# First projection of a decoder layer: weight tiles by blocks of input channels instead of by group

## The diff under test

A tile now holds two blocks of input channels for all four groups, so tile i and quarter i of the input belong together, and the four groups' sums grow side by side in four PSUM banks. Tiles and quarters are issued in turn, each pair's tile first. ScalarE and VectorE split tile 1 behind the first quarter, tile 2 behind the second, and tile 3 behind the last. ScalarE's squares come after all of these splits. The four sums are complete together, after the fourth tile.

```diff
-    x_d = nc.dram_tensor("xT", [P, KT, T], F32, kind="ExternalInput").ap()
+    x_d = nc.dram_tensor("xT", [KT // 2, P, 2, T], F32, kind="ExternalInput").ap()
...
             for n in range(N_END):
                 s, before = slot_of(n)
-                if n == 1:
-
-                    for i in range(4):
-                        x_part(i)
-                elif n in (2, 3, 4):
-
-                    sp.wait_ge(x_in[n - 1], 16)
+                if n in (2, 3):
+
+                    sp.wait_ge(x_in[n - 2], 16)
+                elif n in (4, 5):
+                    sp.wait_ge(x_in[n - 2], 16)
...
                 sp.dma_start(slots[s][:, :], w_d[n]).then_inc(slot_in[s], 16)
+                if n < KT // 2:
+                    x_part(n)
...
                 a.activation(hT_h[:, k, :], xT[:, k, :], ACT.Identity, scale=vec[:, V_AGAIN + k:V_AGAIN + k + 1]).then_inc(hT_h_done, 1)
-            high(1)
+                if k in (1, 3):
+                    high(k // 2 + 1)
+            high(3)
...
             for k in range(KT):
                 a.activation(sq[:, k, :], xT[:, k, :], ACT.Square).then_inc(sq_done, 1)
-                if k == 3:
-                    high(2)
-            highs(3, i_ks + 1)
+            high(i_ks)
...
-            lows(1, 2)
+                if k in (1, 3):
+                    lows(k // 2 + 1)
+            lows(3)
...
                 v_.tensor_tensor(sq[:, 0:n, :], sq[:, 0:n, :], sq[:, n:2 * n, :], ALU.add).then_inc(sq_added, 1)
-            lows(3)
...
             for g in range(GROUPS):
 
-                dve.wait_ge(split_used, g + 1)
+                dve.wait_ge(split_used, GROUPS)
...
+            def project_blocks(i):
+
+
+                s = parts(N_KCVC + i)
+                for kk in range(2):
+                    k = 2 * i + kk
+                    pe.wait_ge(hT_done, k + 1)
+                    for g in range(GROUPS):
+                        c = slice((GROUPS * kk + g) * P, (GROUPS * kk + g + 1) * P)
+                        t_.matmul(bank[g][:, :], wh[:, s, c], hT_h[:, k, :], start=(k == 0), stop=False)
+                        t_.matmul(bank[g][:, :], wl[:, s, c], hT_h[:, k, :], start=False, stop=False)
+                        m = t_.matmul(bank[g][:, :], wh[:, s, c], hT_l[:, k, :], start=False, stop=(k == KT - 1))
+                m.then_inc(split_used, 1)
...
             for g in range(GROUPS):
-                project(N_KCVC + g, bank[g])
+                project_blocks(g)
```

More of the change, by code:

```diff
@@ L371, in x_part @@
             def x_part(i):
-                sp.dma_start(xT[:, 2 * i:2 * i + 2, :], x_d[:, 2 * i:2 * i + 2, :]).then_inc(x_in[i], 16)
+                sp.dma_start(xT[:, 2 * i:2 * i + 2, :], x_d[i]).then_inc(x_in[i], 16)
             for n in range(N_END):
                 s, before = slot_of(n)
-                if n == 1:
-                    for i in range(4):
-                        x_part(i)
-                elif n in (2, 3, 4):
-                    sp.wait_ge(x_in[n - 1], 16)
+                if n in (2, 3):
+                    sp.wait_ge(x_in[n - 2], 16)
+                elif n in (4, 5):
+                    sp.wait_ge(x_in[n - 2], 16)
                 if before in SPLIT:
@@ L894, in parts, with project @@
                 return split_index(n) % SPLIT_RING
-            def project(n, dst, between=None):
+            def project(n, dst):
                 s = parts(n)
                 for k in range(KT):
-                    if between:
-                        between(k)
                     c = slice(k * P, (k + 1) * P)
-                    if n == N_KCVC:
-                        pe.wait_ge(hT_done, k + 1)
                     t_.matmul(dst[:, :], wh[:, s, c], hT_h[:, k, :], start=(k == 0), stop=False)
@@ L1239, in pair @@
         return cols(w, c, c + HD)
-    tiles = [cols(w_in, COL_KC + HD * g, COL_VC + HD * g) for g in range(GROUPS)]
+    kcvc = np.stack([cols(w_in, COL_KC + HD * g, COL_VC + HD * g) for g in range(GROUPS)], axis=2)
+    tiles = [kcvc[:, 2 * i:2 * i + 2] for i in range(KT // 2)]
     tiles += list(np.concatenate([w_in[:, :, HD * h:HD * h + HD] for h in heads], axis=2))
@@ L1283 @@
         window = padded[OWN * c:OWN * c + T]
-        in_maps.append({**shared, "xT": np.ascontiguousarray(window.reshape(T, KT, P).transpose(2, 1, 0)),
+        in_maps.append({**shared, "xT": np.ascontiguousarray(window.reshape(T, KT // 2, 2, P).transpose(1, 3, 2, 0)),
                         "x_own": np.ascontiguousarray(window[T - OWN:].reshape(OWN, 2, DH).transpose(1, 0, 2).reshape(P, DH)),
```

## The program it belongs to

```python
def rmsnorm(x, g):
    xf = x.astype(jnp.float32)
    y = xf * lax.rsqrt(jnp.mean(xf * xf, axis=-1, keepdims=True) + NORM_EPS)
    return (y * g.astype(jnp.float32)).astype(x.dtype)

def nsa_mixer(h, w_in, cmp_pos, cmp_w1, cmp_w2, w_out):
    splits = [Q_DIM + i * NSA_KV_DIM for i in range(7)]
    q, kc, vc, ks, vs, kw, vw, gate_logit = jnp.split(h @ w_in, splits, axis=-1)
    ...
    k_cmp = compress(kc, cmp_pos[0], cmp_w1[0], cmp_w2[0])
    v_cmp = compress(vc, cmp_pos[1], cmp_w1[1], cmp_w2[1]).astype(f32)
    ...
    o = gc[..., 0:1] * o_cmp + gc[..., 1:2] * o_sel + gc[..., 2:3] * o_win
    return o @ w_out

x = x + nsa_mixer(rmsnorm(x, attn_norm), ...)
x = x + conv_glu_mlp(rmsnorm(x, mlp_norm), ...)
return rmsnorm(x, final_norm)
```

## Where the time went without the edit

| | before |
|---|---|
| median of 3 runs | 256.92 us |
| the profiled execution's own time | 256.68 us |
| its span on the profiled core | 254.8 us |
| PE busy | 239.4 us (94%) |
| DVE busy | 98.4 us |
| ACT busy | 68.6 us |
| DMA moved | 57.93 MB, mean 227 GB/s |
| L905, L906, L907 matmuls (all split projections), idle ahead | 26.8, 25.9, 25.9 us; 3.7 us |

### Its profile

One profiled execution on the slowest core, in us unless ns is written; L12 is line 12 of the kernel. 1 busy time (PEld: TensorE's weight loads), 2 busy tenths in 40 slices (PEclk: granted clock), 3 DMA queues, 4 the chain that ended last, 5 costly groups with the idle time before them and its releaser, 6 DMA issues.

```text
span 254.8 us, 3714 instructions; the slowest of 8 cores (251.0 to 254.8 us)
## 1 busy us (share of the span) xinstructions
PE 239.4 (94%) x1477; PEld 141.5 (56%) x1477; DVE 98.4 (39%) x248; ACT 68.6 (27%) x131; POOL 57.0 (22%) x111
## 2 busy tenths in 40 slices
PE   8679999999999999997959999999999999999991
PEld 8458873678888887664749643432333323253330
DVE  3463619313543101465486310200436262558002
ACT  3459012183212113655323310101020303032001
POOL 3001060005950000226580000010505051452000
PEclk9889999979999999999997999999999999999998
DMA  7999970699834202999995000699999999999921
GB/s 172 269 306 316 319 290 3 148 303 319 285 97 149 87 0 74 259 313 325 331 330 185 0 3 0 177 272 349 314 313 366 321 334 334 305 310 329 347 101 41
DMA packets 16577, 57.93 MB, mean 227 GB/s; under 512 B 1840, under 2 KB 2480, under 8 KB 16560
## 3 DMA queue, kind: packets, MB, share of 16 engines
q1 hardware_dynamic: 15840, 56.50, 69.6%
q10 hardware_dynamic: 720, 1.20, 1.6%
HBM read 57.43 MB, written 0.26 MB: 226 GB/s over the span
## 4 chain that ended last, share of the span: by engine, by line
PE 59%; issue 20%; POOL 7%; DMA 5%; DVE 4%; ACT 2%; SPq 1%; POOLq 0%; DVEq 0%
PE bank L1061 9%; POOL conv L473 7%; PE bank L905 6%; PE bank L915 6%; PE bank L907 5%; PE bank L906 5%; DMA slot<-weights 5%; PE bank L1088 5%; PE bank L1162 4%; PE bank L990 3%; PE bank L1107 3%; PE bank L1015 3%; PE bank L922 3%; PE bank L1177 1%; SPq L372 1%
## 5 line engine op out<-in xcount | busy, mean ns | idle before, releaser
L1162 PE MATMUL bank<-slot,hT 128*64 128x512 f32 (+1 forms) x192 | 40.7, 563 | 0.0
L905 PE MATMUL bank<-hT_h,wh 128*128 128x512 f32 x64 | 26.8, 419 | 3.7 <-DVE hT_l L679 2.3
L473 POOL TENSOR_SCALAR conv<-uT,vec 128x64 f32<-128x64 f32 x44 | 18.6, 441 | 44.0 <-ACT uT L522 44.0
L907 PE MATMUL bank<-hT_l,wh 128*128 128x512 f32 x64 | 25.9, 405 | 0.0
L906 PE MATMUL bank<-hT_h,wl 128*128 128x512 f32 x64 | 25.9, 405 | 0.0
L1162 PEld LDWEIGHTS bank<-slot,hT 128*64 128x64 f32 x192 | 12.6, 136 | 23.1 <-issue 22.2
L515 ACT ACTIVATE wh<-slot 128x1024 fp32r<-128x1024 f32 x12 | 12.7, 1056 | 45.0 <-DMA slot<-weights 25.3
L862 DVE SCALAR_TENSOR_TENSOR conv<-uT,vec,conv 128x64 f32<-128x64 f32 x88 | 21.1, 282 | 8.8 <-POOL conv L473 3.7
L666 DVE TENSOR_TENSOR wl<-slot,wh 128x1024 fp32r<-128x1024 f32 x12 | 15.6, 1303 | 21.7 <-ACT wh L515 21.7
L738 DVE CUSTOM_DVE_ANT_0 prob<-bank,bias 128x512 f32<-128x512 f32 (+1 forms) x17 | 11.1, 688 | 26.6 <-PE bank L990 24.0
L1177 PE MATMUL bank<-slot,hT2h 128*32 128x512 f32 (+1 forms) x192 | 20.1, 560 | 0.0
(11 more groups left out here) (173 smaller groups left out, 314.5 us busy)
## 6 DMA issues: line engine op xcount, KB each, us to landing
slot<-weights SPq DMA_DIRECT2D x102, 512.0 KB, 12.6
xT_s<-xT SPq DMA_DIRECT2D x4, 512.0 KB, 9.7
tab<-positions ACTq DMA_DIRECT2D x1, 673.5 KB, 11.3
x<-x_own SPq DMA_DIRECT2D x1, 256.0 KB, 7.9
fgain<-final_gain SPq DMA_DIRECT2D x1, 256.0 KB, 13.2
out<-result SPq DMA_DIRECT2D x1, 256.0 KB, 2.0
wg<-w_gate ACTq DMA_DIRECT2D x1, 192.0 KB, 8.3
w2k<-w_k ACTq DMA_DIRECT2D x1, 128.0 KB, 12.8
```

Of the source, the lines that this page charges most:

```text
L473: g_.tensor_scalar(conv[:, c % 2, side, b, :], uT[:, c % 2, side, b, HALO:Q], vec[:, V_TAP + 2 * 2 * FT + m:V_TAP + 2 * 2 * FT + m + 1], v ...
L905: t_.matmul(dst[:, :], wh[:, s, c], hT_h[:, k, :], start=(k == 0), stop=False)
L907: m = t_.matmul(dst[:, :], wh[:, s, c], hT_l[:, k, :], start=False, stop=(k == KT - 1))
L1162: t_.matmul(bank[c % 2][OWN * z:OWN * z + OWN, 0:w], hT2[:, k, :], side(k, z), start=(k == 0), stop=(k == KT - 1))
```

## Forecast, written ahead of the run

TensorE was taken to set the pace: about 3 us gained at the front returns as a gap ahead of the sums, summing to 0 us; 0.6 us added for later transfers sharing bandwidth gave 257.5 us, range 255.3 to 260.0.

## Timing with the edit

Change in run time: +1.6%.

| | before | changed |
|---|---|---|
| median | 256.37 us (255.0 to 257.19, 4 runs) | 260.21 us (259.09 to 260.81, 4 runs) |
| ratio to before, 95% interval | | 1.0155 [1.0127, 1.0184] |
| profiled execution: its own time, its slowest core's span | 256.68, 254.8 us | 260.66, 258.9 us |
| median over the 8 cores: TensorE starts the product with the diagonal, behind the fourth tile | 36.29 us | 40.73 us |

The change makes the kernel slower by 1.55% (the interval leaves out 1), about 4 us. The page of the changed kernel (busy tenths and granted clock in 40 slices of 6.5 us) has the place already: a hole in PE in slice 5 and a granted clock of 0.5 in slice 6.

A forecast was written before the change was run, and what follows sets the result against it.

The forecast's parts named there:

- Early waits removed: TensorE's projection start: with early waits gone, three tiles at 5.7 us each are through at about 27 us, some 3 us earlier.
- A gap ahead of the sums of squares eats the gain: TensorE after the third tile: a gap of about 3 us ahead of the sums, whose start stays unmoved; sum 0 us.
- When the last quarter lands: Last input quarter, behind all four weight tiles: 4.31 MB in at about 17.9 us, against 14.30 us before; 0.6 us added for later transfers.
- From landing to the end of the additions: VectorE's additions begin 7.9 us after the last quarter, at 25.8 us, and end 4.28 us later, at 30.1 us.
- Sums and fourth tile "as before": TensorE behind the gap: 1.2 us of sums and 5.7 us of projection, the same as in the kernel before.
- the way in which it might end slower: Last quarter landing at 19.5 us and TensorE's clock dropping behind the new gap: about 259.5 us; chance of slower 0.34.
- The rest moves with TensorE: Stages after the diagonal product: they hang on TensorE and move with it, adding nothing of their own.

## Afterwards

### Why the prediction missed

The main cause of the slower time: TensorE waits for the squares' additions between the third and the fourth tile, because all of ScalarE's squares now come behind the last input quarter, and it loses half its clock behind that wait. Both are in the trace of the changed kernel, on its slowest core: 3.22 us of waiting, then 2.3 us for the sums instead of 1.2, and 7.7 us for the fourth tile instead of 5.7. With TensorE's sums moved behind the fourth tile and the product with the diagonal behind the query projection, and ScalarE and VectorE left late, the time fell from 260.21 us (1.0155 of the kernel before) to 254.13 us (0.9939); with six of the eight squares taken as soon as their quarters were there, it fell to 255.82 us (1.0007).

I had forecast 257.5 us (255.3 to 260.0), with no change beyond 0.5% as the likeliest; it was 260.21 us. Point by point:

- **Early waits removed.** Right, though the slowest core gained less by it: three tiles in a row from the first products were to be through at 27 us, 3 us earlier than before. TensorE starts at 10.85 us (the forecast kept 9.94) and then goes through three tiles without a wait, by 29.0 us; a low clock at 12 to 15 us (0.67 in the stretch from 10 to 15 us) took the rest. In the median over the cores it is through at 27.1 us. Before, the second tile's split held it until 18.99 us.
- **A gap ahead of the sums of squares eats the gain.** Right as a mechanism: the sums need all of the input, and the last quarter now comes behind all four weight tiles. 3.22 us against about 3 foretold.
- **When the last quarter lands.** Mis-sized: 17.9 us forecast, 20.19 us measured on the slowest core, 19.73 us in the median of the cores. The estimate took the old rates and only the 4.31 MB that had to be there. The rates are not where it missed on most cores: added up from the trace, 4.31 MB had moved by 17.4 us in the median (by 19.0 us on the slowest core). But at the landing itself 4.4 to 4.9 MB had moved, 0.44 MB too much in the median, nearly all of tiles issued behind the last quarter: about 1.5 us at some 300 GB/s, by my estimate, where I had added 0.6 us. Without SyncE's waits for earlier quarters between the transfers it was 4.80 MB and 18.24 us in the median; four traces with the waits have 18.15 to 19.73 us, so what the waits do to the landing is not shown. In the Trainium skill, "DMA: Bandwidth & Descriptors", section "Queues, rings and completion order", completion is said not to be in issue order for one issuing engine. The trace does not show this, as SyncE's first nine transfers landed in the order of their issue on all eight cores; it shows that a later one takes bandwidth before an earlier one is through.
- **From landing to the end of the additions.** Right: 7.9 us forecast to the start of the additions, 27.83 - 20.19 = 7.6 us measured; the additions took 4.28 us in both kernels.
- **Sums and fourth tile "as before".** This is the step that failed most. I had written 1.2 + 5.7 us, and put the falling clock only into the way in which it might end slower, at 259.5 us; less 1.6 us there for a later landing, that leaves the clock about 1 us. It took 2.3 + 7.7 us, 3.1 us more, and all eight cores of the trace fell to the low clock there, at a price of 1.7 to 3.9 us each. The kernel before had shown the event: matmuls stretched from 0.39 to 0.63 us behind the wait at 9.94 us on the slowest core, and on two others of the eight at the same place. A new wait of 3 us of the same engine should have had the full price of the low clock in the sum, and not only in the way to end slower.
- **The rest moves with TensorE.** Right: from the start of the next split projection, 38 of the 48 cores in the six traces need 201.1 to 201.5 us to their end, whether they get there at 47 us or at 57; seven need 199.7 us, and three, all in the kernel before, 202.5 to 202.8 us.

The sum, mended, for the slowest cores: 2.3 us later sums (32.26 against 30.00 us by the timeline) and 3.1 us by the clock give 5.4 us, of which 5.26 us are left at the next split projection, less 1.16 us for a clock drop that the kernel before had at 50 to 55 us and this one has not: 4.1 us, the difference of the spans. Why that later drop stays away was not tried.

### What to carry to other kernels

When work is put in the order of its inputs' arrival, look for the one reduction that needs them all: it should move out of the middle of the matmuls in the same edit, or be fed piece by piece. A wait that moves from the front into the middle of TensorE's work is priced as the wait and the matmuls at half clock behind it; here each new wait of over 0.9 us ahead of the sums cost 1.6 us or more on top. And the landing of the last of a row of transfers is to be estimated with what is issued behind it as well: here about 0.4 MB of later transfers had moved by then. Last, one trace is one execution: with the same transfers the landing's median over the cores moved by 1.6 us between four traces.

### What the runs showed of the hardware

- Behind the wait the granted clock goes from 1.0 to half: 512-column matmuls start 0.227 us apart at the one level and 0.427 us at the other. That is 2.4 and 1.2 GHz. The Trainium skill, "TensorE: Matmul & The Clock Gate", section "Wait — 56ns, not 53.3ns?", has 426.7 ns at 1.2 GHz and 215.7 at 2.4 for 512 columns; the low level agrees with the trace, the high one is 11 ns shorter than here.
- Waits of under a microsecond ahead of the sums can be enough to lose the clock. Over the five traces that keep the sums between the third and fourth tile (40 cores), none of the 16 cores that waited 0.47 us or less ahead of the sums lost the clock behind them; all 19 that waited 0.91 us or more did; of five between 0.57 and 0.79 us, three did. Right behind these waits come the sums, 20 matmuls of a single column; in the kernel before, waits of 1.34, 1.38 and 1.56 us with 512-column matmuls on both sides (three cores, 15 to 19 us) cost no clock. Whether the difference lies in what follows the wait was not tried.
- VectorE's low part of the fourth tile took 2.09 us instead of 1.23 us in the changed kernel, while GpSimd's product of the input with the gains ran (22.45 to 23.52 us). So it did on all eight cores, with 2.09 to 2.10 us; in the kernel before none of the first four tiles' low parts ran beside that product, and each took 1.22 or 1.23 us. It lies off the path: TensorE was through with the third tile only 4 us later.
